# Splitting the next pair's first input pieces in every attention pass, and loading them ahead of the first store

## What was changed

SyncE now waits for the low part of the pass's last piece and issues the four loads of the next pass in every pass, the last too, ahead of the store of chunk 0. The conditions around the splits on ScalarE and VectorE are gone, so that the last pass also splits three pieces (of the same stored input, nobody uses them). At the end of the phase SyncE also waits for the last loads.

```diff
             with sp.Fori(0, PAIRS) as g:
                 for n in range(X_RING, PIECES):
                     load_x(g, n)
-                store_o(g, 0)
-                with sp.If(g < PAIRS - 1):
-                    sp.wait_ge(piece_low, g * PIECES + PIECES)
-                    for n in range(X_RING):
-                        load_x(g, n)
-                for q in range(1, CHUNKS):
+                sp.wait_ge(piece_low, g * PIECES + PIECES)
+                for n in range(X_RING):
+                    load_x(g, n)
+                for q in range(CHUNKS):
                     store_o(g, q)
             for u in range(2):
                 sp.wait_ge(o_stored[u], 16 + 8 * CHUNKS * PAIRS)
+            for n in range(X_RING):
+                sp.wait_ge(x_loaded[n], PAIRS * (16 * PIECES // X_RING) + 16)
...
                 for n in range(N):
                     if n in PIECES_AT:
-                        with act.If(g < PAIRS - 1):
-                            split_piece(g + 1, PIECES_AT.index(n))
+                        split_piece(g + 1, PIECES_AT.index(n))
...
                 for n, (u, i, lead, m) in enumerate(steps):
                     if n in PIECES_AT:
-                        with dve.If(g < PAIRS - 1):
-                            split_piece(g + 1, PIECES_AT.index(n))
+                        split_piece(g + 1, PIECES_AT.index(n))
```

## What the kernel has to compute

```python
proj = h @ w_in                       # h is the normalised input, 2048 x 1024
q, k, v, ... = split(proj)            # 512 columns each, 8 heads of 64
for blk in range(seq // Q_BLOCK):
    z = einsum(q_blk, k[:kv]) * inv_sqrt_d
    log_stay = where(past, log_sigmoid(-z), 0)
    log_between = cumsum(log_stay, reverse=True) - log_stay
    a = where(past, exp(log_sigmoid(z) + log_between), 0)
    out_blk = einsum(a, v[:kv])
```

## Where the time went without the edit

| | |
|---|---|
| time, median of 3 runs | 2913.51 us (2908.12 to 2915.43) |
| profiled execution's own time | 2910.83 us |
| its span | 2908.9 us |
| PE busy | 2497.8 us (86%) |
| DVE busy | 1701.6 us (58%) |
| ACT busy | 1246.9 us (43%) |
| split, high part (L724 ACT) | 128 times, 79.5 us busy, 623 ns each |
| split, low part (L805 DVE) | 128 times, 88.4 us busy, 692 ns each |
| scan (L862 DVE, all shapes) | 241.4 us busy in the group of 128x512 |

### Profiler output for the unedited kernel

One profiled execution on the slowest core, in us unless ns is written; L12 is line 12 of the kernel. 1 busy time (PEld: TensorE's weight loads), 2 busy tenths in 40 slices (PEclk: granted clock), 3 DMA queues, 4 the chain that ended last, 5 costly groups with the idle time before them and its releaser, 6 DMA issues. The chain is left out here.

```text
span 2908.9 us, 38971 instructions
## 1 busy us (share of the span) xinstructions
PE 2497.8 (86%) x11726; PEld 1895.2 (65%) x11727; DVE 1701.6 (58%) x1602; ACT 1246.9 (43%) x1792; POOL 820.5 (28%) x512
## 2 busy tenths in 40 slices
PE   4969989989899889999998899398999899998850
PEld 2747547456466478787786788386777677776640
DVE  5744755746646654544443444666677856778828
ACT  3523754645646633332322222154454543455515
POOL 1000101001000043435351100055455544655533
PEclk7989999999899999999999999599999999999985
DMA  7334113022030165555553443287578865768789
GB/s 254 133 109 109 35 43 92 26 63 66 19 91 23 34 195 177 154 179 158 180 159 124 161 158 130 82 318 260 198 283 331 282 238 216 283 272 314 277 299 386
DMA packets 232927, 502.38 MB, mean 173 GB/s; under 512 B 20098, under 2 KB 136834, under 8 KB 208131
## 3 DMA queue, kind: packets, MB, share of 16 engines
q1 hardware_dynamic: 190244, 364.34, 36.7%
q0 software_dynamic: 28384, 103.82, 10.3%
q10 hardware_dynamic: 14208, 33.04, 2.9%
HBM read 416.74 MB, written 84.41 MB: 172 GB/s over the span
## 5 line engine op out<-in xcount | busy, mean ns | idle before, releaser
L1655 DVE TENSOR_TENSOR moe_low<-moe_raw,moe_high 128x2048 fp32r<-128x2048 f32 x128 | 451.5, 3546 | 92.6 <-ACT moe_high L1768 92.6
L1655 POOL TENSOR_TENSOR moe_low<-moe_raw,moe_high 128x2048 fp32r<-128x2048 f32 x64 | 313.1, 4892 | 418.5 <-ACT moe_high L1768 417.9
L1768 ACT CAST moe_high<-moe_raw 128x2048 fp32r<-128x2048 f32 x192 | 355.2, 1910 | 38.1 <-issue 33.3
L862 DVE TENSOR_TENSOR_SCAN att_prod<-att_stay,att_prod,all_causal 128x512 f32<-128x512 f32 x192 | 241.4, 1311 | 45.2 <-ACT att_stay L760 45.1
L672 PEld LDWEIGHTS att_turned<-all_ident,att_prod 128*128 128x128 f32 x1088 | 123.2, 148 | 160.7 <-DVE att_prod L862 127.2
L963 PE MATMUL mix_gate_ps<-mix_hT_high,mix_wg_high 128*128 128x512 f32 x512 | 201.8, 394 | 27.2 <-DVE mix_hT_low L1073 17.5
L805 DVE TENSOR_TENSOR att_piece_low<-att_x,att_piece_high 128x512 fp32r<-128x512 f32 x128 | 88.4, 692 | 226.2 <-ACT att_piece_high L724 225.5
L1702 PE MATMUL moe_down<-moe_high,moe_act_hT_high 128*128 128x512 f32 x352 | 153.2, 435 | 67.7 <-issue 63.9
L1800 ACT CAST moe_act_hT_high<-moe_turned 128x512 fp32r<-128x512 f32 x44 | 25.8, 587 | 431.9 <-DVE moe_y L1861 229.2
L672 PE MATMUL att_turned<-all_ident,att_prod 128*128 128x128 f32 x1088 | 170.4, 295 | 43.4 <-DVE att_prod L862 39.9
L769 ACT COPY att_prodT<-att_turned 128x512 f32<-128x512 f32 (+3 forms) x320 | 156.0, 531 | 111.5 <-PE att_turned L672 110.6
(11 more groups left out here) (287 smaller groups left out, 5750.1 us busy)
## 6 DMA issues: line engine op xcount, KB each, us to landing
moe_raw<-in_w_exp_gate SPq DMA_DIRECT2D x64, 1024.0 KB, 7.9
moe_raw<-in_w_exp_up SPq DMA_DIRECT2D x64, 1024.0 KB, 8.7
moe_raw<-in_w_exp_down SPq DMA_DIRECT2D x64, 1024.0 KB, 5.6
att_x<-hT_rows SPq DMA_DIRECT2D x128, 256.0 KB, 3.2
mix_raw_g<-in_w_in SPq DMA_DIRECT2D x64, 512.0 KB, 4.0
y_rows<-moe_y ACTq DMA_DIRECT2D x44, 512.0 KB, 8.0
mix_raw_mod<-in_w_ada POOLq DMA_DIRECT2D x32, 512.0 KB, 5.3
y_rows<-moe_zero SPq DMA_DIRECT2D x21, 512.0 KB
```

Source lines behind the costliest of these rows:

```text
L862: dve.tensor_tensor_scan(prod[:, n % PROD_RING, h, 0:m * P], stay[:, n % 2, h, 0:m * P], mask, start, ALU.mult, ALU.max).then_inc(prod_don ...
L1655: eng.tensor_tensor(low[:, c], raw[:, c], high[:, c].bitcast(F32), ALU.subtract).then_inc(low_done[c], 1)
L1768: act.copy(high[:, c], raw[:, c]).then_inc(high_done[c], 1)
```

## Measured

Slower: a run takes 0.6% more time than it did.

The changed kernel took 2928.62 us, the median of 5 runs (2927.38 to 2934.36), beside 2912.41 us for the kernel before (5 runs, 2908.12 to 2915.43). The ratio is 1.006, with a 95% interval of 1.0045 to 1.0075: slower by 0.6%, some 16 us where 10.7 us were forecast. The median lies just inside the range in microseconds, near its upper end; taken as a loss over the kernel before it is 16.2 us, a little more than the 15.5 us that the upper end stood for (2929 on 2913.5), and half as large again as the sum said.

A forecast was written before the change was run, and what follows sets the result against it. The prediction took VectorE to pace the attention loop, with the last pass on the path. Three extra splits, +12.5 us, less a removed wait of 1.8 us, gave +10.7 us on 2913.5: 2924 us, range 2917 to 2929 us.

The forecast's parts named there:

- the sum: Whole kernel: +12.5 us for the last pass less 1.8 us for a removed wait, +10.7 us on 2913.5 us.
- the last pass pays: Attention phase, fourth pass: it now splits three pieces that nobody uses, and lies on the path, +12.5 us.
- the round trip: At each split, VectorE needs ScalarE's high part before scanning step 24; it idled 4.08 us against 0.53 us without a split.
- The branches, read as free: Conditions around the splits cost nothing: in the last pass six scans ran without a gap although the condition was tested.
- the two terms: Attention phase: +12.5 us for three unused splits in the fourth pass, and -1.8 us for a wait removed in pass one.
- late piece: Pass one: ScalarE waited 1.80 us for a piece loaded late; asking for pieces ahead of the store removes this wait.
- perhaps some tenths: Second and third passes: asking for the pieces ahead of the store gains perhaps some tenths of a us.

## Review

### Why the prediction was right in its direction and too small in its size

**The main cause, and the forecast that the last pass pays.** The prediction said that the kernel gets slower because the last of four passes now splits three pieces that nobody uses. That is the cause: the stretch from the first to the last store of that pass went from 46.83 to 60.97 us. With the conditions back around the splits and the new loads kept, it took 46.83 us again and the kernel 2911.04 us beside 2911.74 us for the kernel before. The direction and the place of the loss were forecast for the right reason.

**Why a split is so dear.** The prediction blamed the round trip: ScalarE makes the high part behind the sigmoids of the step after, and VectorE stands still for it. With ScalarE's part made one step earlier, and nothing else changed, VectorE's waits in the last pass fell from between 3.7 and 5.3 us to between 1.4 and 2.0 us, each pass became 9.9 to 11.0 us shorter, and the kernel took 2884.9 us, 43.7 us less than the changed kernel. Each engine keeps to its order: in the last pass of the changed kernel the sigmoids that the next scan needed were there at 961.71 us, and VectorE, idle for 3.73 us, still did the low part first and began that scan at 965.08 us. The Trainium skill, "TensorE: Matmul & The Clock Gate", section "Architectural detail: the array is 16× 32×32, not 1× 128×128", calls the queues of ScalarE and VectorE strict FIFO. The trace agrees, by these 3.73 us of idle VectorE.

**The branches, read as free.** That held. The same work with two tested conditions at every split, on both engines, took 2923.4 us, beside 2928.62 us for the changed kernel, and its first three passes were no longer than those without branches. The Trainium skill states in "Advanced Engine Details and Errata", section Control Flow Timing, about 108 ns for a compare-and-branch; for 24 of them on an engine that is an estimate of 2.6 us, or 0.65 us in a pass, if each stood on the path. The first three passes show none of it; the last was 0.76 us longer with the tests (61.73 for 60.97 us), which one trace cannot tell from the scatter of such passes. At one such place VectorE was waiting for the high part anyway, 3.74 us with the tests as without them, and ScalarE went from the sigmoids to the high part without a gap.

**The step that failed: the two terms were taken as fixed.** The sum took 12.5 us for the last pass, credited 1.8 us for a late piece in the first pass, and put the other two passes at "perhaps some tenths". Measured from the issue of a pass's first store to the end of its last, the last pass cost 14.14 us; the first gained nothing (61.40 us for 61.19 us), though its wait for the piece was gone; the second gained 0.6 us and the third 4.3 us (58.79 us for 63.06 us). The price of 12.5 us came from the first two splitting passes, which agreed once the late piece was taken off. The third, in the same trace of the kernel before, was left out, and it took 63.06 us (809.55 + 15.04 - 761.53), 16.2 us more than the pass without splits:

```profile
761.53 0.35 SPq L590 DMA_DIRECT2D oT_rows<-att_o  x1
...
809.55 15.04 SPq L590 DMA_DIRECT2D oT_rows<-att_o  x3
```

So one price for three splits did not exist even there. The missing step is TensorE's clock. The first stall of the changed kernel's last pass leaves TensorE idle for 3.23 us, and the clock is lower behind it: 0.52 in the 5 us in which it ends. The 294 matmuls of that pass were busy for 51.2 us, where they took 45.1 us in the kernel before. How long the clock stays low, and whether it falls again behind the next split, differs from pass to pass with the same instructions. Passes that split at the old place took 58.6 to 59.4 us at a clock of 0.94 and 61.0 to 61.7 us at 0.89; two in which it read 0.86 (the third, before and with the new loads alone) took 63.1 and 62.9 us. The first pass of the kernel before took 61.19 us at 0.92, with the late piece in it. With the new loads alone the first pass ran at 0.94 and took 59.06 us, 2.1 us less, which is about the 1.8 us that were credited; in the changed kernel the same pass ran at 0.89 and gave them back. In each of the three kernels whose last pass splits, the first and the last pass read a lower clock than the two in the middle; no run shows why, and no run set the clock by itself. The Trainium skill, "TensorE: Matmul & The Clock Gate", section "Part 1: The HAM clock gate (the "warmup" mystery)", says that the gate knows two rates, 1.2 and 2.4 GHz, and that recent activity decides between them. The values between 0.5 and 1.0 here are means over stretches, and the trace agrees in kind: 1.00 over the stretch in which the wait of 3.23 us begins, 0.52 over the one in which it ends.

**What is left over.** In the pair of traces the attention ends 12.2 us later (the last pass +14.1, the first three -4.6 together, the projections between them +2.5, the rest 0.2). That this comes near the forecast 10.7 us is luck: the errors of the terms nearly cancel. The median of the whole kernel is 16.2 us up, and the spans of the two traces differ by 17.9 us. The rest lies in the experts' phase, whose code is the same: 943.8 us before and 949.6 us after, from the first load of weights to the first gather behind them (the stretches ahead of it changed by -2.9 and +3.1 us). That phase took 940.2 us in the trace with the loads alone, 945.0 us in the one with two conditions at each split and 949.5 us in the one with the earlier high part, and the runs of the kernel before lie between 2905 and 2919 us. So it moves by some microseconds for reasons that these traces do not settle, and no part of it is shown to be the change's or shown not to be: some 4 us of the 16.2 stay open. The same work with two conditions at each split had a median 11.7 us above that of the kernel before (its ratio of 1.0046 makes it 13.4 us), which is nearer to what the attention phase accounts for.

### What to carry to other kernels

Work that is put into the gaps of a loop of engines has a price set by its place in each engine's order more than by its length: here one split, 1.3 us of work, cost 4 to 5.4 us, and 0.7 to 1.2 us when ScalarE did its part one step earlier. It was dear because the consumer met it one round trip before the producer did. A condition that leaves such work out did not show here where one engine waited anyway and the other went on without a gap; test it before removing it, and price what it saves. Before taking such a price from some passes of a loop, read every pass: here three passes of the same work differed by up to 3.7 us in one trace. Before crediting a removed wait in such a loop, look at TensorE's granted clock behind it: passes of the same instructions lay 2 to 4 us apart, at different clocks.

### What the runs showed of the hardware that was not expected

Tests of a condition around the splits, 24 on each of two engines, did not lengthen any pass by more than 0.8 us. Passes of the same instructions, with stalls that left TensorE idle for about 3 us, took three lengths, near 59, 61 and 63 us, at granted clocks of 0.94, 0.89 and 0.86. Taking 1.9 us out of VectorE's first wait (5.65 us, then 3.74) shortened the first pass to 59.06 us in one kernel, and left it at 61.40 us in another with the same instructions there but for the conditions.
